# Half the columns in the pool and sequence Fourier products, with sums and differences on VectorE

## The edit

For the pool means, each half of the tokens (`tt`) streams only the columns that its windows reach, 129 to 136 or 128 to 135 of 256, and the two windows of a pair take turns. For the sequence transform, the cosine part makes columns 0 to 128 and the sine part columns 1 to 127, into separate places of the bank. ScalarE copies the sine part in reversed order to the upper half of the spectrum, and the columns 0 and 128 of the cosine part; VectorE then adds cosine and sine part for columns 1 to 127 and subtracts them, reversed, for columns 129 to 255. Five semaphores of the opening become one, with the same waits by count.

```diff
-                                for g in (2 * (e * NH + i), 2 * (e * NH + i) + 1):
-                                    r = HD * (g % 2)
-                                    for tt in range(TT):
-                                        last = pe.matmul(by_half(bank)[r:r + HD, i, s * S:(s + 1) * S],
-                                                         up2[:, 2 * s + tt, g * HD:(g + 1) * HD],
-                                                         k2[:, K2_POOL + (4 * tt + g) * S:K2_POOL + (4 * tt + g + 1) * S],
-                                                         start=tt == 0, stop=tt == TT - 1)
+                                for tt in range(TT):
+                                    for g in (2 * (e * NH + i), 2 * (e * NH + i) + 1):
+                                        r, (lo, hi) = HD * (g % 2), pool_reach(tt, g)
+                                        at = K2_POOL + (4 * tt + g) * S
+                                        last = pe.matmul(by_half(bank)[r:r + HD, i, s * S + lo:s * S + hi],
+                                                         up2[:, 2 * s + tt, g * HD:(g + 1) * HD], k2[:, at + lo:at + hi],
+                                                         start=tt == 0, stop=tt == TT - 1, skip_group_check=True)
...
-                                    for part in range(2):
+                                    for part, (to, lo, hi) in enumerate(((0, 0, N_EVEN), (N_EVEN, 1, S - N_EVEN + 1))):
                                         at = K2_FN + (2 * tt + part) * S
-                                        last = pe.matmul(by_half(bank)[:, i, s * S:(s + 1) * S],
+                                        last = pe.matmul(by_half(bank)[:, i, s * S + to:s * S + to + hi - lo],
                                                          ab[:, 2 * s + tt, e * NH + i, part * P:(part + 1) * P],
-                                                         k2[:, at:at + S], start=tt == 0 and part == 0,
-                                                         stop=tt == 1 and part == 1)
+                                                         k2[:, at + lo:at + hi], start=tt == 0 and part == 0,
+                                                         stop=tt == 1, skip_group_check=True)
...
+                    elif name == "fourier_seq":
+
+                        y, sums = spectrum(e), two_parts(bank)
+                        act.activation(y[:, :, S - 1:N_EVEN - 1:-1], sums[:, :, N_EVEN:S], ACT.Copy)
+                        act.activation(y[:, :, 0:N_EVEN:N_EVEN - 1], sums[:, :, 0:N_EVEN:N_EVEN - 1], ACT.Copy).then_inc(
+                            odd_moved.sem, 1)
...
+                    elif name == "fourier_seq":
+
+                        y, sums = spectrum(e), two_parts(bank)
+                        reach(dve, odd_moved, e + 1)
+                        link(dve.tensor_tensor(y[:, :, 1:N_EVEN - 1], sums[:, :, 1:N_EVEN - 1],
+                                               y[:, :, S - 1:N_EVEN - 1:-1], ALU.add))
+                        dve.tensor_tensor(y[:, :, N_EVEN:S], sums[:, :, N_EVEN - 2:0:-1], y[:, :, N_EVEN:S],
+                                          ALU.subtract).then_inc(done.sem, 1)
...
+N_EVEN = S // 2 + 1
...
+def pool_reach(tt, g):
+
+    left = POOL_WINDOWS[g] // 2
+    right = POOL_WINDOWS[g] - 1 - left
+    return (0, P + left) if tt == 0 else (P - right, S)
```

More of the change, by code:

```diff
@@ L212 @@
                      prob2_ready=16, prob2_t_ready=16, o_read=8, silu_soft=8, silu_log=8, silu_exp=8,
-                     result_ready=12, result_hi=12, result_low=12, conv_ready=2, conv_hi=2, conv_low=2)
+                     result_ready=12, result_hi=12, result_low=12, conv_ready=2, conv_hi=2, conv_low=2, odd_moved=2)
 EVACUATED2_COUNT = 21
@@ L364, in layers @@
         evacuated = [m.sem(f"evacuated{i}") for i in range(2)]
[L365 to L368, removed]
+        c_expd, c_cleared, c_ready, cols_ready = (m.sem(n) for n in ("c_expd", "c_cleared", "c_ready", "cols_ready"))
+        pos_ready, ang_ready, sin_ready, table_ready = (
+            m.sem(n) for n in ("pos_ready", "ang_ready", "sin_ready", "table_ready"))
+        opening_turned = m.sem("opening_turned")
+        c_turned, pos_spread, x_turned, cols_turned, cols2_turned = 1, 2, 3, 7, 8
         neg_ready = m.sem("neg_ready")
@@ L634, in layers @@
         x_tok_out = area_a[:, 0:TT * D].rearrange("p (t d) -> p t d", t=TT)
-        cols2_in, cols2_turned, cols2_ready, ctx_in, const2_in = (
-            m.sem(n) for n in ("cols2_in", "cols2_turned", "cols2_ready", "ctx_in", "const2_in"))
+        cols2_in, cols2_ready, ctx_in, const2_in = (
+            m.sem(n) for n in ("cols2_in", "cols2_ready", "ctx_in", "const2_in"))
         ctx_turned, ctx_copied, ctx_squared, ctx_summed, ctx_guess, ctx_used, ctx_full_ready, ctx_hi_made, ctx_low_made = (
@@ L853, in second @@
                 Counted(second_sems[n], SECOND_COUNTS[n] * l) for n in ("silu_soft", "silu_log", "silu_exp", "result_ready", "result_hi", "result_low"))
+            odd_moved = Counted(second_sems["odd_moved"], SECOND_COUNTS["odd_moved"] * l)
             conv_ready, conv_hi, conv_low = (Counted(second_sems[n], SECOND_COUNTS[n] * l) for n in ("conv_ready", "conv_hi", "conv_low"))
@@ L888, in by_half, with two_parts, spectrum @@
                 return bank[:].rearrange("p (h t) -> p h t", h=NH)
+            def two_parts(bank):
+                return bank[:].rearrange("p (a t) -> p a t", a=2)
+            def spectrum(e):
+                return yf[:, e, :].rearrange("p (s t) -> p s t", s=2) if ctx_out else yf[:, :, 0:S]
             jobs = [(s, p, i) for s in range(SEQ2) for p in range(2) for i in range(2)]
@@ L1283, in evacuate @@
                         act.activation(ab[:, e, :, :], bank[:].rearrange("p (f c) -> p f c", f=2), ACT.Copy).then_inc(done.sem, 1)
+                    elif name == "fourier_seq":
[3 more added lines that the diff above has]
+                            odd_moved.sem, 1)
                     else:
-                        dst = {"uf": uf, "cb": cb, "cc": cc, "pool_mean": dt, "fourier_seq": yf}[name]
+                        dst = {"uf": uf, "cb": cb, "cc": cc, "pool_mean": dt}[name]
                         act.activation(dst[:, halves(e), 0:T], by_half(bank), ACT.Copy).then_inc(done.sem, 1)
@@ L1932, in tensor @@
                         pe.transpose(t_bank[0][:, 0:n_rows2], rows2, k[0:n_rows2, K_IDENT:K_IDENT + n_rows2]).then_inc(
-                            cols2_turned, 1)
+                            opening_turned, 1)
                     if l == DEPTH - 1:
@@ L2101, in scalar @@
                     if l == 0 and j == COLS2_STEP:
-                        act.wait_ge(cols2_turned, 1)
+                        act.wait_ge(opening_turned, cols2_turned)
                         act.activation(keep.cols2[:], t_bank[0][:, 0:n_rows2], ACT.Copy).then_inc(cols2_ready, 1)
@@ L2455, in _ @@
                 n = 3 * KT
-                pe.transpose(c_ps, c_rows, k[0:n, K_IDENT:K_IDENT + n]).then_inc(c_turned, 1)
+                pe.transpose(c_ps, c_rows, k[0:n, K_IDENT:K_IDENT + n]).then_inc(opening_turned, 1)
                 pe.wait_ge(pos_ready, 1)
-                pe.matmul(pos_ps, k[0:1, K_ONES:K_ONES + P], pos_f, start=True, stop=True).then_inc(pos_spread, 1)
+                pe.matmul(pos_ps, k[0:1, K_ONES:K_ONES + P], pos_f, start=True, stop=True).then_inc(opening_turned, 1)
                 def start_unit(i):
@@ L2477, in _ @@
                     if t % 2:
-                        last.then_inc(x_turned, 1)
+                        last.then_inc(opening_turned, 1)
                 start_unit(4)
@@ L2483, in _ @@
                                         k[0:N_ROWS, K_IDENT:K_IDENT + N_ROWS])
-                last.then_inc(cols_turned, 1)
+                last.then_inc(opening_turned, 1)
                 for t in range(KT):
@@ L2506, in _ @@
                 act.activation(keep.ident_bf[:], k[:, K_IDENT:K_IDENT + P], ACT.Copy).then_inc(neg_ready, 1)
-                act.wait_ge(c_turned, 1)
+                act.wait_ge(opening_turned, c_turned)
                 act.activation(c_exp, c_ps, ACT.Exp, scale=-1.0).then_inc(c_expd, 1)
                 for i in range(4):
-                    act.wait_ge(x_turned, i + 1)
+                    act.wait_ge(opening_turned, x_turned + i)
                     act.activation(keep.x[:, 2 * i:2 * i + 2, :], x_banks[i][:].rearrange("p (k t) -> p k t", k=2),
@@ L2518, in _ @@
                 act.preload_act_table_set(LN_EXP)
-                act.wait_ge(cols_turned, 1)
+                act.wait_ge(opening_turned, cols_turned)
                 act.activation(all_cols[:], cols_ps.rearrange("p (l r) -> p l r", l=DEPTH), ACT.Copy).then_inc(
@@ L2543, in _ @@
                                   c_ps[:, KT:3 * KT].rearrange("p (v k) -> p k v", v=2), ALU.mult).then_inc(c_ready, 1)
-                dve.wait_ge(pos_spread, 1)
+                dve.wait_ge(opening_turned, pos_spread)
```

## What the kernel has to compute

```python
POOL_WINDOWS = (2, 4, 8, 16)      # 64 features each
F_HEADS = 4                       # 64 features each

def _fourier_branch(u, z, w_fourier):
    b, n, _ = u.shape
    uf = u.astype(jnp.float32).reshape(b, n, F_HEADS, F_DIM)
    y = jnp.fft.fftn(uf, axes=(1, 3), norm='ortho').real.reshape(b, n, W_F).astype(u.dtype)
    return jax.nn.silu(z) * (y @ w_fourier)

def _pool_branch(u, z, pool_w, pool_scale):
    ...
    for i, w in enumerate(POOL_WINDOWS):
        left = w // 2
        right = w - 1 - left
        lo = jnp.clip(pos - left, 0, n)
        hi = jnp.clip(pos + right + 1, 0, n)
        sl = slice(i * POOL_DIM, (i + 1) * POOL_DIM)
        mean = (cs[:, hi, sl] - cs[:, lo, sl]) / (hi - lo).astype(jnp.float32)[None, :, None]
        d = (mean - u[..., sl].astype(jnp.float32)).astype(u.dtype)
        outs.append(d @ pool_w[i])
    ...

# a layer: x + gate * (concat([o_f, o_att, o_c, o_p]) @ w_out)
```

## Baseline

| engine | busy, us | share of the span |
|---|---|---|
| PE | 1350.7 | 97% |
| DVE | 866.8 | 62% |
| ACT | 746.1 | 53% |
| POOL | 118.7 | 9% |

### One profiled run, no edit

How to read it: one execution, slowest core, us unless ns; L and a number is a source line. 1 busy time by engine, 2 the same in 40 slices (tenths; PEclk the granted TensorE clock), 3 DMA queues, 4 the chain that set the end, 5 groups by cost and what they waited for, 6 DMA issues and landing times.

```text
span 1395.7 us, 24838 instructions
## 1 busy us (share of the span) xinstructions
PE 1350.7 (97%) x10420; PEld 1227.3 (88%) x10420; DVE 866.8 (62%) x1291; ACT 746.1 (53%) x1212; POOL 118.7 (9%) x72
## 2 busy tenths in 40 slices
PE   6999999999999999998999999999999999998998
PEld 2898889998999998997999999999998778687978
DVE  3557976667778776469655476544574535428664
ACT  3466575554645534565666545553554564436562
POOL 0000000100000000000000110000103433142000
PEclk9999999999999999999999999999999999999999
DMA  8965565676799995644754468875552212032430
GB/s 336 378 192 181 160 211 174 214 270 228 233 331 363 353 367 185 204 144 128 245 158 144 156 207 284 297 239 175 180 186 65 91 62 91 31 100 91 136 107 31
DMA packets 194723, 269.54 MB, mean 193 GB/s; under 512 B 5038, under 2 KB 174387, under 8 KB 188339
## 3 DMA queue, kind: packets, MB, share of 16 engines
q1 hardware_dynamic: 194610, 267.94, 57.8%
HBM read 266.87 MB, written 1.05 MB: 192 GB/s over the span
## 4 chain that ended last, share of the span: by engine, by line
PE 79%; DVE 11%; ACT 5%; issue 2%; DMA 2%; SPq 1%; DVEq 0%; ACTq 0%
PE first_dense L1670 13%; PE first_dense L1672 13%; PE first_dense L1674 13%; PE first_dense L1006 5%; PE first_dense L1009 5%; PE first_dense L1008 5%; DVE first_w_lo L543 2%; PE first_misc L240 2%; PE first_s L1670 2%; PE first_s L1674 2%; PE first_s L1672 2%; PE first_dense L1843 2%; ACT first_w_hi L537 2%; DMA first_raw<-in_w_ada 1%; PE first_o L1674 1%
## 5 line engine op out<-in xcount | busy, mean ns | idle before, releaser
L543 DVE TENSOR_TENSOR first_w_lo<-first_raw,first_w_hi 128x1024 fp32r<-128x1024 f32 (+2 forms) x304 | 367.4, 1219 | 245.7 <-ACT first_w_hi L537 244.3
L537 ACT ACTIVATE first_w_hi<-first_raw 128x1024 fp32r<-128x1024 f32 (+2 forms) x304 | 313.9, 1041 | 230.9 <-PE first_dense L1674 84.1
L1670 PE MATMUL first_dense<-first_h_parts,first_w_hi 128*128 128x256 f32 x1312 | 374.6, 285 | 2.2 <-DVE first_h_parts L2280 1.7
L1672 PE MATMUL first_dense<-first_h_parts,first_w_hi 128*128 128x256 f32 x1312 | 371.2, 283 | 0.0
L1674 PE MATMUL first_dense<-first_h_parts,first_w_lo 128*128 128x256 f32 x1312 | 371.1, 283 | 0.0
L1670 PEld LDWEIGHTS first_dense<-first_h_parts,first_w_hi 128*128 128x128 f32 x1312 | 251.5, 192 | 12.4 <-issue 9.2
L1672 PEld LDWEIGHTS first_dense<-first_h_parts,first_w_hi 128*128 128x128 f32 x1312 | 251.6, 192 | 0.1
L1674 PEld LDWEIGHTS first_dense<-first_h_parts,first_w_lo 128*128 128x128 f32 x1312 | 251.6, 192 | 0.0
L1008 PE MATMUL first_dense<-first_parts,first_w_hi 128*128 128x512 f32 (+1 forms) x400 | 137.0, 342 | 0.0
L1006 PE MATMUL first_dense<-first_h_parts,first_w_hi 128*128 128x512 f32 (+1 forms) x336 | 118.5, 353 | 0.0
L1009 PE MATMUL first_dense<-first_h_parts,first_w_lo 128*128 128x512 f32 (+1 forms) x336 | 115.6, 344 | 0.0
(11 more groups left out here) (399 smaller groups left out, 2646.8 us busy)
## 6 DMA issues: line engine op xcount, KB each, us to landing
first_raw<-in_w_in SPq DMA_DIRECT2D x78, 1024.0 KB, 5.4
first_raw<-in_w_ff SPq DMA_DIRECT2D x64, 1024.0 KB, 6.7
first_units<-in_w_ada SPq DMA_DIRECT2D x34, 1024.0 KB, 6.1
first_units<-in_w_mod SPq DMA_DIRECT2D x17, 1024.0 KB, 6.8
first_raw<-in_w_out SPq DMA_DIRECT2D x16, 1024.0 KB, 5.1
first_mb<-in_w_ada SPq DMA_DIRECT2D x10, 1024.0 KB, 7.6
first_mb<-in_w_mod SPq DMA_DIRECT2D x7, 1024.0 KB, 7.8
first_raw<-in_w_uq SPq DMA_DIRECT2D x6, 768.0 KB, 4.6
```

Source lines behind the costliest of these rows:

```text
L537: act.activation(w_hi[g % SPLIT][:, c], raw[g % CHUNK_RING][:, c], ACT.Copy).then_inc(hi_made, 1)
L543: dve.tensor_tensor(w_lo[g % SPLIT][:, c], raw[g % CHUNK_RING][:, c], w_hi[g % SPLIT][:, c].bitcast(F32), ALU.subtract).then_inc(lo_made, 1)
L1670: pe.matmul(out, still[0](t), moving[0](t), start=start and t == n == 0, stop=False, skip_group_check=True)
L1672: pe.matmul(out, still[0](t), moving[1](t), start=False, stop=False, skip_group_check=True)
```

## A guess before measuring

TensorE in the Fourier products and VectorE's queue around them were taken to set the pace where the change acts. The terms 0 - 2.0 + 2.4 gave +0.4 us; it predicted 1399.4 us, between 1397.0 and 1402.6 us.

## Measured

Run time stayed within half a per cent, up by 0.29%.

The changed kernel takes 1401.47 us in the median (1399.41 to 1403.74), the kernel before beside it 1398.51 us; the ratio is 1.0029 with a 95% interval of 1.0021 to 1.0037, so it is slower by 0.2 to 0.4%. By the ratio the loss is about 4 us, where the medians differ by 3.0. A second set on another occasion gave 1402.19 us beside 1397.61 us, a ratio of 1.0034 (1.0024 to 1.0044).

What follows compares the result with a forecast made beforehand.

Steps and rivals of the forecast that it cites:

- likeliest case: Whole kernel: no change that counts, predicted at 1399.4 us; chances same 0.68, slower 0.24, faster 0.08.
- The pool products are worth nothing: Pool products, both layers: about 0.9 us shorter for each of three units, but they fill a wait for VectorE, so 0.
- 2.0 us less in layer 0: Layer 0 sequence Fourier products: 3.0 to 3.3 us less, tail about 0.9 us more; net about 2.0 us less before output product.
- 2.4 us later in layer 1, because VectorE's program has the convolution ahead of the spectrum: Layer 1 output product: waits for VectorE's spectrum behind the convolution, begins at 1366.9 us, 2.4 us later; dense products move too.
- 0 - 2.0 + 2.4: Whole kernel: pool products 0, layer 0 2.0 us less, layer 1 2.4 us later; sum +0.4 us.
- the way to the other side: Layer 1: TensorE idles almost 5 us, clock falls to 1.2 GHz, output product's 1.96 us doubles; about 1402.5 us; slower 0.24.

## Looking back

### Why the prediction was right in its range and wrong in its likeliest case

The prediction called for no change that counts, at 1399.4 us within 1397.0 to 1402.6. The measured 1401.47 us lies in the range and is slower by no more than 0.2 to 0.4%. But its sum gave the change +0.4 us, and the medians of the two sets of runs gave 3.0 and 4.6 us (1398.76 + 0.4 is 1399.2, so the forecast also lay 0.2 us above its own sum).

**The main cause.** The change makes TensorE wait longer, and behind longer waits its clock fell from 2.4 to 1.2 GHz; unchanged products then ran at half speed. With extra products that only fill this idle, and VectorE's order and work left as they are, the kernel takes 1398.15 us instead of 1402.19 us, which within the noise is the time of the kernel before (1397.61 us beside them, ratio 1.0005, interval 0.9996 to 1.0014). The change had lost 4.6 us there, and about 4.0 of them are the clock's. By the profiles they lie in two places: the transposes and head products of layer 0, and the output product of layer 1 with the dense products behind it. A third fall, before the transposes of layer 1, is not shown to be the change's: it was there with the idle filled too, and with the pool products of before put back, behind the same wait as before. The longest of the idles, 4.5 to 4.7 us ahead of the output product of layer 1, comes from the order of work on VectorE: the spectrum that TensorE needs is made behind a convolution.

**"The pool products are worth nothing": half right.** That halving them wins nothing on the path held: from them to the transposes of layer 1 it is 3.94 us after and 3.95 before. The step that failed is taking a longer wait for a free one. The products kept TensorE busy while it waited for VectorE; without them the idle before those transposes grew from 1.95 to 2.82 us, and in layer 0 from one wait of 1.19 to two of 0.9 and 1.9. With the pool change alone the kernel took 1399.1 us beside 1397.25 us (ratio 1.0012, interval 1.0003 to 1.0021). A fall in layer 0 cost 1.6 to 1.7 us; it was there in four of five profiles with the short pool products and no filling in layer 0, and in none of the three others.

**"2.0 us less in layer 0": right.** From the sequence Fourier products to the output product it became 5.72 us instead of 7.95, 2.23 us less; the instructions went from 0.22 to 0.13 us each, where 0.12 was taken.

**"2.4 us later in layer 1, because VectorE's program has the convolution ahead of the spectrum": right.** The output product began 6.54 to 6.71 us after the Fourier products instead of 4.47, so 2.1 to 2.2 us later. With the convolution put behind the spectrum its wait fell from 4.5 to 1.9 us, and the kernel took 1398.47 us beside 1397.25 us (ratio 1.0004, interval 0.9996 to 1.0013).

**The sum: 0 - 2.0 + 2.4 was right for all that it counted, and the time was not.** By the trace 2.23 us won and 2.1 to 2.2 lost cancel. The term left out of the sum is the clock, which the prediction had only as the way to the other side, at 1402.5 us, by one fall at the output product of layer 1. That fall came: the product took 3.75 us instead of 1.96, and from its start to the end it was 33.88 us (33.63 and 32.90 in two other profiles with the same order on VectorE) instead of 31.26. With the wait filled it was 31.27 and 31.29 us. So 1.6 to 2.6 us belong in the sum for this place, less than the 3.3 us between 1399.2 and 1402.5. The two profiles of the changed kernel show another 2.5 and 2.7 us of falls where the prediction had none: 2.54 us before the transposes of layer 1 and none in layer 0 in one, 1.15 and 1.58 us in the other. That the measured time came so near to 1402.5 us is therefore in part luck: of the falls it names only one.

The Trainium skill, page "TensorE: Matmul & The Clock Gate", Part 1, says that "the default state is throttled, and activity releases the throttle", with two levels; the stretches here agree, at 0.50 or 1.00 wherever a stretch lies wholly on one level.

**What stays open.** Before the transposes of layer 1 the clock fell in three of four profiles behind a wait of 2.82 us and in two of four behind 1.76 to 1.95 us, the length that the kernel before has without a fall in its one profile. So what decides there isn't the length of the wait alone, and whether the change makes that fall more frequent is not shown. Whether the semaphores merged in the opening move the time was not tried: to the products at 657 us it took 657.35 and 657.93 us in the two profiles with five semaphores and 656.28 to 656.87 us in the six with one, too few to tell it from chance.

### What to carry to other kernels

Before cutting work from an engine that waits right behind it, ask what the longer idle does: here a cut inside TensorE's wait won nothing on the path, and in most profiles the products behind it ran at half speed. So look at the granted clock of the stretch, not only at the chain. When a step gains an operation on a second engine, look up what stands ahead of it in that engine's own order; here a convolution did, and putting it one step later brought the time back to within 0.13% of the kernel before. Filling the idle with products that nobody reads is a quick test of whether the clock is the cause.

### What was not expected of the hardware

- The clock fell behind waits of under 2 us: in layer 0 behind waits of 0.9 and 1.9 us with 0.66 us of products between them, in layer 1 once behind a single wait of 1.76 us (there the attention's products, at line 1107 of the changed kernel, took 1.74 instead of 1.09 us).
- The same waits did not always bring a fall: the changed kernel's layer 0 had none in one profile (20.15 us for the stage) and one in the other (21.73 us). Behind the longest waits, 4.5 to 4.7 us, it fell in all three profiles that had one. At 657 us, in code that no change touches, it fell behind the same wait of 2.56 us in four of eight profiles and cost 1.5 us.
- A fall is not always paid for. Six of the eight profiles have one between 1258 and 1282 us; from the output product of layer 0 to the pool products of layer 1 it was 140.2 to 140.7 us with it and 140.5 us without.
- Eight waste products, 3.6 us of TensorE's work inside a wait, made the stage from the output product to the end 1.6 to 2.6 us shorter.
- At the start the granted clock doesn't tell the speed: in the kernel before it reads 1.00 from the first microsecond, yet eight instructions of the same shape at line 240 took 1.94 us at 7.74 us and 1.07 us at 26.23 us.
